# A decoder layer on eight cores: joints between stages rebuilt, own tokens off GpSimd, activation tables called ahead

**Profile.** How to read it: one execution, slowest core, us unless ns; L and a number is a source line. 1 busy time by engine, 2 the same in 40 slices (tenths; PEclk the granted TensorE clock), 3 DMA queues, 4 the chain that set the end, 5 groups by cost and what they waited for, 6 DMA issues and landing times.

```text
span 558.3 us, 10830 instructions; the slowest of 8 cores (550.2 to 558.3 us)
## 1 busy us (share of the span) xinstructions
PE 496.1 (89%) x3644; PEld 467.6 (84%) x3644; DVE 360.5 (65%) x524; ACT 301.9 (54%) x525; POOL 181.8 (33%) x192
## 2 busy tenths in 40 slices
PE   4793999968899999997987999999999799997991
PEld 4682788857799999996986899999999799997990
DVE  1469456696446845936368588778878764444774
ACT  2554667745224643146585576666667563443572
POOL 0039000693136455320007144433443400004303
PEclk8696799998899999998997999999999989999797
DMA  7982133511112352210680255454554576551002
GB/s 175 327 309 75 77 151 151 188 39 38 39 49 77 102 161 79 91 63 14 218 287 14 80 189 187 174 166 163 178 187 154 170 218 220 187 183 50 2 2 78
DMA packets 19870, 74.15 MB, mean 133 GB/s; under 512 B 2236, under 2 KB 4060, under 8 KB 18024
## 3 DMA queue, kind: packets, MB, share of 16 engines
q1 hardware_dynamic: 19816, 73.46, 40.0%
HBM read 72.01 MB, written 1.44 MB: 132 GB/s over the span
## 4 chain that ended last, share of the span: by engine, by line
PE 57%; issue 14%; DVE 11%; ACT 11%; DMA 3%; POOL 2%; SPq 0%; ACTq 0%; DVEq 0%; POOLq 0%
PE bank L1356 48%; ACT wh L565 4%; POOL hid L539 2%; DMA bt<-before_t 2%; DVE wl L929 2%; DVE b_cum L986 1%; PE bank L1370 1%; DVE btl L947 1%; DMA wraw<-weights 1%; DVE mixed L1277 1%; ACT L637 1%; ACT junk L587 1%; PE bank L1385 1%; DVE b_cum L978 1%; ACT opened L900 1%
## 5 line engine op out<-in xcount | busy, mean ns | idle before, releaser
L929 DVE TENSOR_TENSOR wl<-wraw,wh 128x1024 fp32r<-128x1024 f32 x104 | 131.9, 1273 | 80.1 <-ACT wh L565 79.6
L1356 PE MATMUL bank<-hh,wh 128*128 128x264 f32 (+2 forms) x576 | 172.1, 299 | 9.8 <-DVE hl L1271 8.1
L1356 PE MATMUL bank<-hl,wh 128*128 128x264 f32 (+2 forms) x576 | 168.1, 292 | 0.0
L1356 PE MATMUL bank<-hh,wl 128*128 128x264 f32 (+2 forms) x576 | 168.0, 292 | 0.0
L565 ACT ACTIVATE wh<-wraw 128x1024 fp32r<-128x1024 f32 x104 | 108.7, 1051 | 28.0 <-PE bank L1356 21.9
L1356 PEld LDWEIGHTS bank<-hh,wh 128*128 128x128 f32 x576 | 111.1, 193 | 14.4 <-issue 13.1
L1356 PEld LDWEIGHTS bank<-hl,wh 128*128 128x128 f32 x576 | 111.4, 193 | 0.3 <-issue 0.2
L1356 PEld LDWEIGHTS bank<-hh,wl 128*128 128x128 f32 x576 | 111.2, 193 | 0.0
L1356 PE MATMUL bank<-hidden_h,wh 128*128 128x262 f32 x176 | 51.1, 290 | 4.2 <-POOL hidden_l L542 4.2
L508 POOL TENSOR_TENSOR mixed<-mixed,rstd 128x262 f32<-128x262 f32 (+1 forms) x9 | 8.0, 907 | 137.1 <-ACT rstd L639 137.1
L403 POOL TENSOR_TENSOR wraw<-wraw,tab 128x1024 f32<-128x1024 f32 x18 | 40.9, 2289 | 33.6 <-DMA wraw<-weights 33.6
(11 more groups left out here) (285 smaller groups left out, 1043.2 us busy)
## 6 DMA issues: line engine op xcount, KB each, us to landing
wraw<-weights SPq DMA_DIRECT2D x104, 512.0 KB, 3.4
bt<-before_t SPq DMA_DIRECT2D x7, 1024.0 KB, 7.5
bx<-before_f SPq DMA_DIRECT2D x6, 1024.0 KB, 10.3
xe<-x_ext SPq DMA_DIRECT2D x1, 1560.0 KB, 22.2
y_out<-xe SPq DMA_DIRECT2D x8, 132.0 KB
bx<-before_f SPq DMA_DIRECT2D x2, 512.0 KB, 7.0
p_raw<-p_f SPq DMA_DIRECT2D x1, 264.0 KB, 4.5
spatial<-w_spatial SPq DMA_DIRECT2D x1, 256.0 KB
```

The costliest lines, as they stand in the source:

```text
L929: nc.vector.tensor_tensor(wl[:, u % RING, :, :], wraw[u % RAWS][:, :, :], wh[:, u % RING, :, :].bitcast(F32), ALU.subtract).then_inc(w_rea ...
L1356: last = nc.tensor.matmul(out, a, b, start=start and i == 0, stop=stop and i == 2)
```

**Old kernel.**

- time, median of 3 runs: 564.39 us (559.21 to 586.12)
- the profiled execution: 559.87 us; span of its slowest core 558.3 us
- spans of the 8 cores: 550.2 to 558.3 us, mean granted TensorE clock 0.938 to 0.952
- TensorE busy: 496.1 us (89%)
- VectorE busy: 360.5 us (65%)
- ScalarE busy: 301.9 us (54%)
- GpSimd busy: 181.8 us (33%)

**Reference program.**

```python
def _layer(x, p, S0, conv_prefix, lw):
    h = _rmsnorm(x, lw['g_mix_pre'])
    proj = h @ lw['w_in']
    q, k, v, r, glr, u, vs = jnp.split(proj, SPLIT_POINTS, axis=-1)
    ...
    o, S_new = _gla(qh, kh, vh, gh, S0)          # gated linear attention, causal over all 2,048 tokens
    o = _rmsnorm(o, lw['g_gla_out']).reshape(n, l, GLA_WIDTH) * jax.nn.silu(r)
    s_out, v_rows = _sgu(jax.nn.gelu(u), jax.nn.gelu(vs), ...)
    mix = jnp.concatenate([o, s_out], axis=-1) @ lw['w_out']
    x = x + _rmsnorm(mix, lw['g_mix_post'])                                     # joint 0
    f, conv_new = _conv_ffn(_rmsnorm(x, lw['g_ffn_pre']), conv_prefix, lw['w_up'], lw['w_conv'],
                            lw['b_conv'], lw['w_down'])
    x = x + _rmsnorm(f, lw['g_ffn_post'])                                       # joint 1
    gate = jax.nn.sigmoid(_rmsnorm(x, lw['g_ple_in']) @ lw['w_ple_gate'])
    x = x + _rmsnorm((p @ lw['w_ple']) * gate, lw['g_ple_post'])                # the end
    return x, S_new, conv_new, v_rows
```

**Patch.**

- Own tokens: squares on ScalarE, sums, normalization and the rest (`hl`) on VectorE, all in the loop over the earlier groups; GpSimd keeps the gains of the weight units.
- Tables: nine one-element activations (`call_table`) call a function ahead of its use. The inverses of the attention's norm come after the last projection group and not between the last two.
- The embedding product is made in two halves of four groups, one at joint 0, one at joint 1, where filler matmuls (`keep_clock`) stood.
- The output projection's first four groups take the chunks 4 to 7 in two pairs of groups, then 0 to 3 for all four. The first two down groups are side by side.
- The reciprocal root is written to PSUM, the scaled values too. VectorE adds all eight chunks at joints 0 and 1 (GpSimd had three); at the end GpSimd keeps its three, with an Exp of its own. The last chunk's squares go into the sum by a matmul of their own.
- The sum for the next norm is made before the last two blocks of the four groups, not before the last eight. SyncE waits for the rounded mixer output ahead of the load of unit U_OUT + 9, not U_OUT + 5.

```diff
-U_UP = U_PLE + PC
+U_UP = U_PLE + 1
 U_DOWN = U_UP + 2 * FC
-U_GATE = U_DOWN + FC
+U_PLE2 = U_DOWN + FC
+U_GATE = U_PLE2 + 1
...
+def block_at(g, k):
+    first, _ = chunks_of(g)
+    if g in (G_DOWN, G_DOWN + 1):
+        return U_DOWN * BPU + 2 * k + g - G_DOWN
+    return first + k
+
+def side_of(g):
+    return 4 if g in SIDE_BY_SIDE else 2 if g == G_DOWN else 1
...
+        if g == G_OUT:
+            parts = [(order[:4], (g, g + 1)), (order[:4], (g + 2, g + 3)), (order[4:], range(g, g + 4))]
+        else:
+            parts = [(order, range(g, g + side))]
...
-        BY_DVE, BY_POOL = (0, 1, 2, 3, 4), (5, 6, 7)
+        BY_DVE, BY_POOL = (AS_ADDED, AS_ADDED, (0, 1, 2, 3, 4)), (5, 6, 7)
+        f_scaled = [bank[2], bank[3]]
... GpSimd
             pool.wait_ge(xe_in, 16)
-            nc.gpsimd.tensor_tensor(xe_h[:, :, :], xe[:, :, :], xe[:, :, :], ALU.mult).then_inc(xe_squared, 1)
-            for i, w in enumerate((4, 2, 1)):
...
-                nc.gpsimd.tensor_tensor(xe_h[:, 0:w, :], xe_h[:, 0:w, :], xe_h[:, w:2 * w, :], ALU.add).then_inc(xe_added, 1)
             pool.wait_ge(w_gained, 2)
-            for u in range(2, RAWS):
+            for u in range(2, RAWS + RING):
                 gain_unit(u)
...
-            add_to_x(0)
             sum_squares(0)
...
-            add_to_x(1)
             sum_squares(1)
-            add_to_x(2)
+            add_to_x()
... ScalarE
+            def call_table(func):
+                i = next(calls)
+                nc.scalar.activation(table_calls[:, i:i + 1], eps, func).then_inc(tables_called, 1)
...
+            def square_own(i):
+                act.wait_ge(xe_in, 16)
+                here = slice(4 * i, 4 * i + 4)
+                nc.scalar.activation(xe_h[:, here, :], xe[:, here, :], ACT.Square).then_inc(xe_squared, 1)
...
+                if 1 <= g <= 2:
+                    square_own(g - 1)
...
-                if s == 18:
-                    o_inverses()
+            call_table(ACT.Ln)
+            o_inverses()
...
             def finish_stage(n):
                 cols = stage_cols[n]
                 act.wait_ge(sums_made, n + 1)
-                rstd_of(rstd[:, cols], bank[0][:, cols], D, powers, 2 * n)
+                nc.scalar.activation(rstd[:, cols], bank[0][:, cols], ACT.Ln, bias=eps, scale=1.0 / D).then_inc(powers, 1)
+                act.wait_ge(powers, 2 * n + 1)
+                nc.scalar.activation(bank[0][:, cols], rstd[:, cols], ACT.Exp, scale=-0.5).then_inc(powers, 1)
+                if n == 2:
+                    act.wait_ge(powers, 6)
+                    nc.scalar.activation(rstd[:, cols], rstd[:, cols], ACT.Exp, scale=-0.5).then_inc(powers, 1)
... VectorE
+                if g == 2:
+                    add_own_squares(0)
+                if g == 3:
+                    add_own_squares(1)
+                    add_own_squares(2)
+                if g == 4:
+                    norm_own(0)
+                if g == NG - 1:
+                    split_own(0)
+                    split_own(1)
...
-                    nc.vector.tensor_tensor(f[:, o, cols], f[:, o, cols], rstd[:, cols], ALU.mult).then_inc(post_scaled, 1)
+                    nc.vector.tensor_tensor(f_scaled[at % 2][:, cols], f[:, o, cols], bank[0][:, cols], ALU.mult).then_inc(post_scaled, 1)
...
-                        nc.vector.tensor_tensor(x[:, o, cols], x[:, o, cols], f[:, o, cols], ALU.add).then_inc(x_added, 1)
+                        nc.vector.tensor_tensor(x[:, o, cols], x[:, o, cols], f_scaled[at % 2][:, cols], ALU.add).then_inc(x_added, 1)
... TensorE
-                    if near_end and done == n - 2 * count:
+                    if near_end and done == n - 2:
                         near_end()
...
-            in_order(G_OUT, G_PLE + 4)
-            sum_features(0)
-            in_order(G_PLE + 4, G_UP)
+            in_order(G_OUT, G_PLE)
+            sum_first_features(0)
+            in_order(G_PLE, G_PLE + 1)
+            sum_last_features(0)
+            in_order(G_PLE + 1, G_UP)
+            keep_clock(2, 1)
             products(G_UP, 4, lambda: sum_next(0))
-            in_order(G_UP + 4, G_GATE)
-            keep_clock(5, 1)
-            sum_features(1)
-            keep_clock(16, 1)
+            in_order(G_UP + 4, G_PLE2)
+            sum_first_features(1)
+            in_order(G_PLE2, G_PLE2 + 1)
+            sum_last_features(1)
+            in_order(G_PLE2 + 1, G_GATE)
+            keep_clock(2, 1)
             products(G_GATE, 4, lambda: sum_next(1))
```

More of the change, by code:

```diff
@@ L55 @@
 G_PLE = G_OUT + KC
-G_UP = G_PLE + KC
+G_UP = G_PLE + KC // 2
 G_DOWN = G_UP + 2 * FC
-G_GATE = G_DOWN + KC
+G_PLE2 = G_DOWN + KC
+G_GATE = G_PLE2 + KC // 2
 GROUPS = G_GATE + KC
@@ L87, in chunks_of @@
     if g < G_UP:
-        return G_PLE * KC + (g - G_PLE) * PC, PC
+        return U_PLE * BPU + (g - G_PLE) * PC, PC
     if g < G_DOWN:
         return U_UP * BPU + (g - G_UP) * KC, KC
+    if g < G_PLE2:
+        return U_DOWN * BPU + (g - G_DOWN) * FC, FC
     if g < G_GATE:
-        return U_DOWN * BPU + (g - G_DOWN) * FC, FC
+        return U_PLE2 * BPU + (g - G_PLE2) * PC, PC
     return U_GATE * BPU + (g - G_GATE) * KC, KC
+def block_at(g, k):
[5 more added lines that the diff above has]
+    return 4 if g in SIDE_BY_SIDE else 2 if g == G_DOWN else 1
 def block_plan():
@@ L100, in block_plan @@
     while g < GROUPS:
[L101 to L105, removed]
+        side = side_of(g)
+        order = list(enumerate(SIDE_BY_SIDE.get(g, range(chunks_of(g)[1]))))
+        if g == G_OUT:
+            parts = [(order[:4], (g, g + 1)), (order[:4], (g + 2, g + 3)), (order[4:], range(g, g + 4))]
+        else:
+            parts = [(order, range(g, g + side))]
+        for some, groups in parts:
+            for nth, k in some:
+                for e in groups:
+                    at = block_at(e, k)
+                    plan.append((at // BPU, at % BPU, e, k, nth, chunks_of(e)[1]))
         g += side
@@ L499, in _, with add_to_x @@
                 nc.gpsimd.tensor_tensor(mixed[:, H + h, :], mixed[:, H + h, :], ug[:, h, :], ALU.mult).then_inc(sgu_out, 1)
[L501 to L504, removed]
+            def add_to_x():
+                cols = stage_cols[2]
+                pool.wait_ge(powers, 7)
+                pool.wait_ge(f_copied, 3 * KC)
                 def scale(i):
@@ L552, in _ @@
             hide(FC - 1)
-            add_to_x(1)
             sum_squares(1)
-            add_to_x(2)
+            add_to_x()
         @block.scalar
         def _(act):
+            calls = itertools.count()
+            def call_table(func):
+                i = next(calls)
+                nc.scalar.activation(table_calls[:, i:i + 1], eps, func).then_inc(tables_called, 1)
             def round_unit(u):
@@ L796, in _ @@
                     o_squares()
+                if s == 15:
+                    call_table(ACT.Silu)
                 if s == 17:
@@ L861, in _ @@
                 round_unit(U_OUT + AHEAD + o)
+                if o == KC - 1:
+                    round_unit(U_UP + 3)
                 leave(0, o)
-                if o == 6:
+                if o == 4:
                     act.wait_ge(stored, 48)
@@ L866, in _ @@
                     nc.scalar.activation(ph[:, :, :], p_raw[:, :, :], ACT.Copy).then_inc(p_high, 1)
[L867 to L870, removed]
+            embed_out(0)
             finish_stage(0)
-            for o in range(4, KC):
+            for o in range(1, 4):
                 embed_out(o)
@@ L910, in _ @@
                 round_unit(todo.pop(0))
+            embed_out(4)
             finish_stage(1)
+            for o in range(5, KC):
+                embed_out(o)
             next_inputs(1)
@@ L995, in keys_before, with add_own_squares, norm_own, split_own @@
                                         b_end[:, :, :], ALU.mult).then_inc(keys_made, 1)
+            def add_own_squares(i):
+                w = 4 >> i
+                if i:
+                    dve.wait_ge(xe_added, i)
+                else:
+                    dve.wait_ge(xe_squared, 2)
+                nc.vector.tensor_tensor(xe_h[:, 0:w, :], xe_h[:, 0:w, :], xe_h[:, w:2 * w, :], ALU.add).then_inc(xe_added, 1)
+            def norm_own(i):
+                dve.wait_ge(xe_powers, 2)
+                dve.wait_ge(xe_summed, 1)
+                here = slice(4 * i, 4 * i + 4)
+                nc.vector.tensor_tensor(xe_h[:, here, :], xe[:, here, :],
+                                        xe_rstd[:, :].unsqueeze(1).to_broadcast([P, 4, XE]), ALU.mult).then_inc(xe_normed, 1)
+            def split_own(i):
+                dve.wait_ge(bx_ready, NG + 1)
+                dve.wait_ge(h_high, i + 1)
+                here = slice(4 * i, 4 * i + 4)
+                nc.vector.tensor_tensor(hl[:, here, :], xe_h[:, here, :], hh[:, here, :].bitcast(F32), ALU.subtract)\
+                    .then_inc(h_ready, 1)
             def gain_first(u):
@@ L1023, in _ @@
                     split_before(1)
+                if g == 5:
```

(25 more changed lines are left out.)

90 lines of the change are left out of this document (38 added, 52 removed).

**Predicted.** TensorE was taken to bound the kernel, the change closing its gaps; 27 us off the undisturbed 560 us or so gives 533, and with some 5 us kept back the forecast was 538 us, between 529 and 550.

**Effect.** Run time went down by 5.0%.

| | before | after |
|---|---|---|
| median | 564.39 us | 533.63 us |
| lowest | 559.21 us | 532.22 us |
| span of the slowest core, profiled | 558.3 us | 532.1 us |
| median of the 8 spans | 553.2 us | 529.1 us |
| mean granted TensorE clock of the 8 cores | 0.938 to 0.952 | 0.964 to 0.977 |

The ratio is 0.9497, with a 95% interval of 0.9429 to 0.9564: the kernel is 5% faster. In many runs some cores showed a lower clock throughout (0.91 to 0.92 in most); kernels are compared here on cores without it, as named, and by a run's lowest time where no core had it, which leaves three of the experiments, with lowest times of 552.87, 546.71 and 554.78 us, to their stretches and spans.

The account below looks back on a forecast made before the run.

Parts of the forecast that it names:

- the gap in the chain: Early tokens, 20 to 60 us: 5.48 us in which VectorE waits for nothing shown while GpSimd squares the own tokens.
- 7 + 3: Early tokens: some 7 us return between 20 and 60 us, and 3 us between 105 and 165 us.
- 1 us for a table load ahead of the first group: Early tokens: the table load ahead of the first group gives 1 us.
- 6 less 1: Joint 0: about 6 of the 13 us saved, and the later sum for the next norm gives back 1.
- The 1 us that the later sum for the next norm was to give back: Joint 0: loss of 1 us set against the 6 us saved there.
- kept back 5 us: Whole kernel: some 5 us held back for VectorE's adds and own tokens, and a lower clock after joints with fewer fillers.
- 2 us for Silu and Ln no longer swapped: Mixer: output projection starts 2 us earlier, as the tables are no longer swapped between the last two groups.
- the 4.2 us wait vanishes: Down groups: side by side they put twice the work ahead of the last hidden chunk; 4 us in the sum.
- Predicted 3: Joint 1: loses its load and extra sum, gains from PSUM, hides half the embedding product where fillers stood; 3 us.
- Predicted 2 us, of them 1.28 for the load: End: the load of 1.28 us goes and the adds are quicker; 2 us.
- 27 us: Whole kernel: sum of all terms, 7 + 3 + 1 + 2 + 6 - 1 + 4 + 3 + 2.

**Why the prediction was right, and which steps of it missed.**

**The main cause.** 11.6 of the 26.4 us came off in the first 150 us, where the squares, sums, normalization and split of the core's own tokens left GpSimd. In the kernel before, GpSimd's square was

```profile
36.63 5.39 POOL L422 TENSOR_TENSOR xe_h<-xe 128x3120 f32<-128x3120 f32 x1 [28.06 <-DMA xe<-x_ext]
```

and VectorE beside it did

```profile
36.66 7.50 DVE L941 TENSOR_TENSOR bxl<-bx,bxh 128x2048 fp32r<-128x2048 f32 x1 [1.49 <-ACT bxh L579]
...
49.62 1.79 DVE L978 COPY b_cum<-b_cum 128x2 f32<-128x2 f32 x1
```

while in the kernel after the same split, the next one and the same two-element copy were

```profile
36.77 2.29 DVE L970 TENSOR_TENSOR bxl<-bx,bxh 128x2048 fp32r<-128x2048 f32 x1 [1.51 <-ACT bxh L585]
...
39.58 3.39 DVE L976 TENSOR_TENSOR btl<-bt,bth 128x2048 fp32r<-128x2048 f32 x1
42.89 1.86 DVE L1007 COPY b_cum<-b_cum 128x2 f32<-128x2 f32 x1
```

beside GpSimd's

```profile
37.96 6.76 POOL L427 TENSOR_TENSOR wraw<-wraw,tab 128x1024 f32<-128x1024 f32 x2 [28.65 <-DMA wraw<-weights]
```

The split needs nothing of GpSimd, and took 7.50 us against 2.29: it ended 2.1 us after GpSimd did. By the keys of the second group 8.3 of the 11.6 us had come off. Seven of the 8 cores show such a split before, of 6.4 to 7.5 us; on the eighth VectorE had begun first. The prediction read the gap in the chain as VectorE held up by GpSimd's long operation, and that is shown: with the square alone put back on GpSimd, read by nobody for 33 us, the early stretch took 6.2 us longer; with all of the own tokens' work put back, 11.2. The prediction had 7 + 3 for it, and that step was right in mechanism and size. Part of the time came back as clock and not as waits: between 43 and 62 us TensorE stood at half clock for 10.2 to 16.8 us before, for 0 to 6.8 us after, and for 10.2 us or more with the work put back. The prediction's 1 us for a table load ahead of the first group was not seen: TensorE's first product of these groups began at 14.2 us before, 13.9 after and 14.2 without any table called ahead (medians of 8 cores), and with the own tokens' work put back and the call kept only 0.4 us of the stretch's gain is left. Both are within the noise. The Trainium skill, GPSIMD Engine Reference, section Specifications, says that GpSimd's SBUF interfaces are shared with VectorE, with contention for VectorE instructions that have two SBUF inputs or use both ports in a perf mode; this trace agrees for two SBUF inputs, with 7.50 us for the split. The copy has one SBUF input, and took 1.79 us here and 0.16 in most later groups; no run here shows whether it ran in such a mode.

**Joint 0.** Predicted 6 less 1, measured 6.5 us. Nearly all of it, 5.7 us, came off between the last squares and TensorE's first product of the next stage, which took 10.4 us before and 4.7 after. TensorE's waits there before, core 1 (who waited, for whom, us in total, times, longest):

```profile
PE bank L1356 <- DVE hl L1271: 4.3, 2, 3.6
```

and after, the same core:

```profile
PE bank L1423 <- DVE hl L1335: 1.2, 1, 1.2
```

With the sum put back behind all four embedding groups the joint took 1.5 us longer. With the chunks put back on GpSimd and the values back in SBUF it took 2.6 us longer, and with one of these alone 0.5. What is left, 2.4 us, has the sizes of the table load that stood there (1.28) and of TensorE's wait for the embedding input (1.3), which were not tried alone; some of it is the clock. Seven cores had a stretch at half clock in this joint before, and took 24.3 to 25.9 us for it, the eighth 23.8. The prediction put the gain at joint 0 to the chunks off GpSimd and named PSUM at joint 1, without seeing that they are two ways to the same thing. The 1 us that the later sum for the next norm was to give back shows behind the joint, as a wait of TensorE of 1.2 us for the first scaled up group, and was not tried alone either. That stretch went too; in the kernel before, core 1, it was

```profile
298.00:304.60 6.60, 5.83 (x27) 5.70 (x27) 6.29 (x11) 3.94 (x11) 3.78 (x5) 0.50 0.00 0
```

with 0.50 as the granted clock, 1.2 of 2.4 GHz. It began 1.4 us after the end of TensorE's 3.6 us wait for the first chunk. In the kernel after, the same core has no such stretch here; core 0 alone has one, of 3.4 us, and its joint took 1.5 us longer than the others'. The prediction feared a lower clock after joints with fewer fillers and kept back 5 us for that and for VectorE's load. The clock rose instead, from 0.938-0.952 to 0.964-0.977, as waits and the stretches behind them went together, and the up groups, with VectorE's added work, took 0.3 us longer at most. So the 5 us should not have been kept back: 538 us was forecast, and 533.63 measured.

**The mixer.** Predicted 2 us for Silu and Ln no longer swapped, so that the output projection starts earlier; measured, with the whole output projection, between 0.2 us less and 0.6 us more, nothing outside the noise. This step failed. Before, core 1, the load of Ln, and TensorE's first product of the output projection behind the swap back:

```profile
251.76 1.28 ACT L637 ACT_TABLE_LOAD   x1 [0.40 <-PE bank L1668]
...
259.57 0.36 PE L1356 MATMUL bank<-ah,wh 128*128 128x264 f32 x1 [3.86 <-ACT mixed L713]
```

After, core 5, ScalarE, VectorE and TensorE:

```profile
244.58 0.39 ACT L728 ACTIVATE mixed<-bank 128x264 f32<-128x264 f32 x1 [3.55 <-PE bank L1423]
244.99 1.28 ACT L563 ACT_TABLE_LOAD   x1
...
247.89 0.69 DVE L1239 TENSOR_TENSOR soft<-bank,soft 128x512 f32<-128x512 f32 x1 [6.18 <-ACT soft L645]
...
251.25 0.36 PE L1423 MATMUL bank<-ah,wh 128*128 128x264 f32 x1 [2.03 <-DVE wl L958]
...
255.45 0.36 PE L1423 MATMUL bank<-ah,wh 128*128 128x264 f32 x1 [1.42 <-DVE al L1256]
```

The wait that the prediction aimed at did shrink, from 3.9 us to 0.9 or 1.0 on every core. But the inverses of the attention's norm now wait for the last projection group (its output leaves at 244.58) and then for a load. VectorE, whose program has them ahead of the rest of a weight unit that ScalarE had rounded by 241 us, stood idle for 6.18 us, and TensorE waited 2.0 us for that rest, on every core, and up to 1.4 us more for the attention's half of the input. That makes 4.4 us of waits on this core, and 2.9 or more on the others, against 3.9. How much a different order would save was not tried.

**The down groups.** Predicted that the 4.2 us wait vanishes, counted as 4; the stretch lost 2.7 us, or 2.1 core by core. The wait for the hidden chunk did go, but in its place TensorE waits 3.0 us for the rest of a weight unit, since the Ln table, called right there, stands 1.28 us ahead of the rounding of four units. This step was mis-sized. With that one call moved behind the third down group's output the wait was 1.5 us, no stretch of half clock followed on any core (six of 8 have one with the call in its place), the down stretch was 2.3 us shorter and joint 1 unchanged; the lowest time was 531.01 us against 532.22.

**Joint 1.** Predicted 3, measured 3.4. Filling it with half of the embedding product works only with the sum between the groups: with the sum behind them it took 4.5 us longer. Without the tables called ahead it took 2.8 us longer, of which 1.3 are the load and the rest a stretch at half clock behind TensorE's longer wait; and with both the chunks on GpSimd and the values in SBUF 2.6 us longer. These add up to far more than 3.4: each is the price of a longer wait in a kernel where the others are short, and they are not shares of the gain.

**The end.** Predicted 2 us, of them 1.28 for the load; measured 2.3, but 2.0 of it are the values in PSUM (with them in SBUF the end took 2.0 us longer) and the load gave 0.2. ScalarE after, core 0:

```profile
518.13 1.28 ACT L563 ACT_TABLE_LOAD   x1
...
519.54 0.40 ACT L839 ACTIVATE sq<-hid 128x262 f32<-128x262 f32 x1
...
520.86 0.48 ACT L856 ACTIVATE rstd<-bank,consts 128x262 f32<-128x262 f32 x1 [0.52 <-PE bank L1764]
```

The load stands ahead of the last chunk's squares now, which the sum waits for: it moved along the chain, not off it. So the 2 us came true by luck in part: the load's 1.28 us were hardly gained, and the quicker adds gave more than was left for them. The Trainium skill, ScalarE activation tables: per-element evaluation and per-set limits, section What a function is on this engine, gives 1283 ns for such a load; the trace agrees with 1.28.

**Taken together**, the nine calls are worth nothing as placed: without any of them the kernel took 533.70 us, against 533.63. Right were the largest term, GpSimd's work beside VectorE's, and the kind of gain at both joints. Wrong were the mixer's 2 us, the 1 us at the start, the size of the down gap, the share of the table load in the end and the 5 us kept back. That the sum (27 us, measured 26.4) fits so closely is luck in part: some 3 us too much for the mixer and the down groups stand against some 2.5 us too little elsewhere, most of it at joint 0.

**What to carry to other kernels.**

Look at the durations of VectorE's operations one by one beside GpSimd's: where the same operation takes 2.3 us alone and 7.5 us beside a long GpSimd one, move GpSimd's work or put one operand in PSUM, and count the two as one remedy, not two. A table called ahead is worth its load only where ScalarE has nothing queued that somebody waits for: place it by the time line, and look at what stands behind it. A wait of TensorE of 2.4 to 3.3 us cost up to 1.5 to 2.4 us more afterwards, in a stretch at half clock that comes on some cores and not on others. So work that shortens such a wait is worth more than the wait, if the chain's own matmul is not put behind it. And look at what an engine's program has queued behind an operation that will wait: at the end of the mixer TensorE waited 2.0 us for weights that stood behind VectorE's wait for something else.

**What the runs showed of the hardware that was not expected.**

- A VectorE split of two SBUF inputs that began 0.03 or 1.4 us after a GpSimd square of 5.39 us ended 2.1 us after it both times (7.50 and 6.11 us long): it waited the whole operation out, rather than share its time. It goes the other way too: with all own work back on GpSimd, core 0's VectorE began its split 0.05 us first and took its usual 2.29 us, and the square took 7.49; with the square alone put back, core 4's began 0.01 us first, and the square took 7.53.
- With one operand in PSUM, VectorE's scale and add took 0.42 to 0.44 us beside GpSimd's operations at the end; with both in SBUF 0.78 and 0.96.
- TensorE's granted clock fell to half behind waits of the same length on some cores only: behind 3.0 us for weights on six of 8 cores, for 3.4 us; behind 2.4 us at joint 1 (no tables called ahead) on six, for 3.4 us; behind 3.3 us there (the sum put late) on all 8, for 3.4 or 6.8 us; behind 1.5 us for weights on none. A stretch of 3.4 us at half clock made its part of the kernel about 1.5 us longer, and a 1.28 us load in the wrong place cost 1.5 us on the cores without it and 3.0 on those with it.
